# A two-layer hybrid decoder: 27 filler products of TensorE taken out

## What was changed

The 8 products at the start become one, which reads the same operands. The 4 and the 16 products in the transition from layer 0 to layer 1 go away. No wait and no other instruction changes.

```diff
                 if l == 0:
                     pe.wait_ge(filler_set, 1)
-                    keep_busy(filler[:, 0:P], filler[:, P:5 * P], 8)
+                    pe.matmul(ps[1], filler[:, 0:P], filler[:, P:5 * P], start=True, stop=True)
                 first_columns(0)
                 if l:
-                    keep_busy(ident16, some_ones, 4)
                     pe.wait_ge(xt_read, 2)
                     unit_of_tile(0, 0)
                     unit_of_tile(1, 0, ms=(0,))
...
                 for p in range(4):
                     pair(last, p, final=True)
                 scatter(4 * octets, 0, 4 * octets + 1)
-                if l + 1 < layers:
-                    keep_busy(ident16, some_ones, 16)
                 pe.reg_add(before_dp, before_dp, 2 * octets)
```

## What the kernel has to compute

```python
D_MODEL = 1024; SEQ = 256; DEPTH = 2; N_EXPERTS = 64; TOP_K = 8; D_EXPERT = 256

def reference(x, w_in, ...):
    for l in range(DEPTH):
        y = token_mixer(x, w_in[l], ...)      # x @ w_in, four mixers side by side, @ w_out
        x = layer_norm(ALPHA * x + y, ln1_g[l], ln1_b[l])
        y = moe(x, router_w[l], ...)          # 64 experts, 8 of them for each token, and a shared one
        x = layer_norm(ALPHA * x + y, ln2_g[l], ln2_b[l])
    return x
```

## Where the time went without the edit

| | before |
|---|---|
| time, median of 3 runs (lowest to highest) | 1332.7 us (1332.25 to 1333.11) |
| the profiled execution: time, span | 1332.62 us, 1330.4 us |
| mean granted clock of TensorE | 0.996 |
| PE busy | 1309.3 us (98%) |
| VectorE, ScalarE busy | 614.3 us (46%), 291.7 us (22%) |
| chain that ended last, by engine | PE 89%, DMA 6%, DVE 3% |
| all idle time of PE that the waits name, longest | 2.8 us, at the start, for the first load |
| input tiles of `X`, 512 KB each | 3.8 us from issue to landing (median) |

### Profiler output for the unedited kernel

The page is one execution under the profiler, slowest core; times in us unless marked ns, Lnnn a source line. Parts: engine busy times, 40 slices in busy tenths (PEclk is TensorE's granted clock), DMA queues, the critical chain, the costliest instruction groups (busy, mean ns, idle before and its releaser), DMA issues.

```text
span 1330.4 us, 17612 instructions
## 1 busy us (share of the span) xinstructions
PE 1309.3 (98%) x6134; PEld 633.1 (48%) x6134; DVE 614.3 (46%) x1355; ACT 291.7 (22%) x560; POOL 0.2 (0%) x4
## 2 busy tenths in 40 slices
PE   8999999999999999999999999999999999999996
PEld 7645443444434443444386464444434444443432
DVE  3456663344434434344454667444434533344435
ACT  3233211111111111111242342111111111121112
POOL 0000000000000000000000000000000000000000
PEclk9999999999999999999999999999999999999998
DMA  6733849999999999999747337699999999999994
GB/s 247 300 128 154 324 149 415 407 414 413 413 413 414 415 413 413 413 414 415 298 161 301 127 145 278 231 411 412 412 414 414 414 413 413 413 415 414 414 413 167
DMA packets 95900, 457.46 MB, mean 344 GB/s; under 512 B 6240, under 2 KB 6640, under 8 KB 76272
## 3 DMA queue, kind: packets, MB, share of 16 engines
q1 hardware_dynamic: 95248, 454.76, 85.5%
q10 hardware_dynamic: 608, 2.11, 0.4%
HBM read 455.79 MB, written 1.06 MB: 343 GB/s over the span
## 4 chain that ended last, share of the span: by engine, by line
PE 89%; DMA 6%; DVE 3%; SPq 1%; issue 1%; ACT 0%; DVEq 0%
PE ps L953 31%; PE ps L895 9%; PE ps L992 8%; PE psA L992 7%; PE ps L765 7%; PE psA L911 6%; DMA wbuf<-in_exp_w_up 5%; PE ps L759 4%; PE psA L807 4%; PE psA L830 2%; PE ps L911 2%; PE psA L970 2%; PE ps L719 1%; DMA stage<-in_w_in 1%; PE psA L920 1%
## 5 line engine op out<-in xcount | busy, mean ns | idle before, releaser
L953 PE MATMUL ps<-wbuf,XT 128*64 128x512 f32 x1024 | 230.7, 592 | 1.6 <-DMA wbuf<-in_exp_w_up 1.6
L953 PE MATMUL ps<-wbuf,misc 128*64 128x512 f32 x1024 | 230.7, 592 | 0.0
L1763 DVE SCALAR_TENSOR_TENSOR misc<-misc,ps 128x256 f32<-128x256 f32 x64 | 30.8, 481 | 379.6 <-ACT misc L1248 379.6
L953 PEld LDWEIGHTS ps<-wbuf,XT 128*64 128x64 f32 x1024 | 73.3, 137 | 148.7 <-issue 143.8
L953 PEld LDWEIGHTS ps<-wbuf,misc 128*64 128x64 f32 x1024 | 73.4, 137 | 145.1 <-issue 145.0
L895 PE MATMUL ps<-SelR,X 128*128 128x512 f32 x512 | 129.7, 404 | 0.2
L1298 DVE TENSOR_TENSOR ACC<-ACC,psA 128x512 f32<-128x512 f32 x189 | 123.7, 682 | 1.4 <-DVE shift L1812 0.2
L992 PE MATMUL ps<-wbuf,misc 128*64 128x512 f32 x512 | 124.0, 605 | 0.0
L992 PE MATMUL psA<-wbuf,misc 128*64 128x512 f32 x512 | 120.7, 592 | 0.0
L911 PE MATMUL psA<-Y,SelT 128*128 128x512 f32 x384 | 116.5, 412 | 0.2 <-DVEq L1827 0.2
L1248 ACT ACTIVATE misc<-ps 128x256 f32<-128x256 f32 x64 | 24.6, 385 | 407.9 <-PE ps L953 407.9
(11 more groups left out here) (287 smaller groups left out, 1121.7 us busy)
## 6 DMA issues: line engine op xcount, KB each, us to landing
wbuf<-in_exp_w_gate SPq DMA_DIRECT2D x128, 1024.0 KB, 15.3
wbuf<-in_exp_w_up SPq DMA_DIRECT2D x128, 1024.0 KB, 18.5
wbuf<-in_exp_w_down SPq DMA_DIRECT2D x64, 2048.0 KB, 17.1
stage<-in_w_in SPq DMA_DIRECT2D x12, 2048.0 KB, 8.3
stage<-in_w_out SPq DMA_DIRECT2D x8, 1024.0 KB, 6.6
rowp<-in_rows SPq DMA_DIRECT2D x4, 1024.0 KB, 7.3
stage<-in_w_in SPq DMA_DIRECT2D x2, 1024.0 KB, 5.4
rowp<-decay_rows ACTq DMA_DIRECT2D x4, 512.0 KB, 9.5
```

The source lines that it names most:

```text
L953: mm = pe.matmul(ps[0][64 * e:64 * e + CAP, :], XG[k][:, CAP * (2 * p + e):CAP * (2 * p + e + 1)], wgu[b][:, e, :, k, :], start=(k == 0), ...
L1763: dve.scalar_tensor_tensor(Hh, HS, gslot, ps[0][:, F:2 * F], ALU.mult, ALU.mult)\
```

## Timing with the edit

The kernel needs nearly the same time, 0.3% more.

| | before | after |
|---|---|---|
| time, median of 11 runs (lowest to highest) | 1332.24 us (1330.83 to 1333.17) | 1336.20 us (1333.34 to 1338.40) |
| ratio | | 1.003, 95% interval 1.0022 to 1.0037 |
| the profiled execution: time, span | 1332.62 us, 1330.4 us | 1336.2 us, 1334.1 us |
| mean granted clock of TensorE | 0.996 | 0.993 |
| PE busy, matmuls | 1309.3 us, 6134 | 1308.5 us, 6107 |

The kernel became slower by 4.0 us, 0.30%. TensorE has 27 products fewer, and is busy for almost as long: what was taken out came back as slower products elsewhere. The granted clock is a share of full speed, 2.4 GHz. In the kernel before it reads 1.00 until 1320.6 us, and 0.50 from there to the end, which makes the mean 0.996; the kernel after has such an end too (from 1324.9 us), and a second stretch at 0.50 between the layers.

A forecast was written before the change was run, and what follows sets the result against it. TensorE was taken as bound by others where the change acts, waiting for loads, ScalarE and VectorE; direct saving 0. Adding 1.1 us for the start and 1.1 for the transition to 1332.7 gave 1334.9 us, range 1332.5 to 1338.2.

The forecast's parts named there:

- two outcomes: Whole kernel: with the clock's fall and a slow start 1337.3 us; with neither, time unchanged.
- the removed products saved nothing directly: Start and transition: the removed products only fill TensorE's waits, so taking them out gives a direct sum of 0.
- The fall of the clock in the transition: Layer 0 to 1: idle TensorE drops to half clock, costing 2.6 us; chance a little under one half, mean 1.1 us.
- the 16 and the 4 were priced as one: Transition: one clock-fall cost, 2.6 us, for removing both sets, with no separate price for either.
- The start, where 8 products became 1: Start: transposes and perhaps part of the 32 products run at half clock; second unit 0.5 to 2 us later, middle 1.1.
- the earlier transposes pay for most of their slowness: Start: without the 7 products the transposes begin before 6.16 us, which pays for most of their half-clock running.

## Review

### Why the prediction was right, and where it was off

**The cause of the result.** The kernel is 4.0 us slower (1332.24 to 1336.20 us) chiefly because TensorE's granted clock falls to 0.50, 1.2 GHz, in the transition between the layers once nothing fills its waits. In the trace after the change it stays there from 662.7 to 672.9 us; the eight first transposes of layer 1 take 1.97 us instead of 1.15 and the 32 projection products behind them 5.95 instead of 3.84, together 2.9 us, all on the chain that ended last. With the transition's 20 fillers alone taken out the kernel took 1335.28 us against 1332.54, 2.7 us more, with the same picture.

**The forecast time and its odds.** The forecast was 1334.9 us, 2.2 us more than before, and the loss was 4.0 us. It was a mean over two outcomes: 1.1 us for the start, and for the transition 2.6 us with a chance of a little under one half. With the clock holding, that working gives 1332.7 + 1.1 = 1333.8 us, with it falling 1336.4, and 1336.20 was measured: the outcome that it held the less likely. So too with its chances: 0.57 for a time within 0.2% and 0.40 for one more than 0.2% slower, and 0.30% slower was measured. The range, 1332.5 to 1338.2 us, took in both outcomes, so that the time fell into it says little for the working.

**That the removed products saved nothing directly: right.** They had filled waits for ScalarE's scaled tile and for VectorE's copy. Without them those waits are 3.99 and 1.56 us instead of 0.52 and 0.70, and the work on either side starts no earlier against the last `scatter`.

**The fall of the clock in the transition: right as a mechanism, and its chance was the step that failed.** The prediction gave it a little under one half and so booked 1.1 us for it. In all five profiled kernels that lack the 16 full-width products (the changed one, and four in which other fillers were kept, put back or made 8 columns wide), the clock fell, though not always for the same time: 10.3 and 10.2 us with nothing in their place, 6.8 us with products of 8 columns, 3.4 us twice with the 4 products kept. In the three with the 16 it never did. Nor was it peculiar to the one profiled execution: the mean granted clock was 0.993 or 0.994 in all 11 executions of the changed kernel, and 0.996 or 0.997 in all 54 of the kernel before that ran beside the experiments. Its size, once it falls, was put at 2.6 us (1.1 for the transposes, 1.5 for the projection); measured were 0.8 and 2.1, together 2.9. The transposes cost less than their double, and the projection more, since the clock came back only some 4.5 us into it.

**That the 16 and the 4 were priced as one: a step too coarse.** Taken out alone the 16 cost 0.8 us (1333.38 against 1332.54 us, interval -0.02% to 0.16%), the 4 nothing (1332.28 us), both together 2.7 us. The 16 prevent the fall. The 4 shorten it, to 3.4 us in the trace: they make TensorE work through the 1.56 us in which VectorE copies, at half rate, and end as the copy ends, so that they delay nothing; the clock is back 0.2 us into the projection, whose 32 products take 3.91 us. Put back into the changed kernel, the 4 alone brought its excess from 4.0 to 1.9 us.

**The start, where 8 products became 1: 1.1 us was the middle of the forecast, and 0 to 1.6 us is what the traces show.** In three traces with 1 product at the start, the first 128x256 products begin at 21.06, 21.88 and 22.34 us; with the 8 kept, between 20.68 and 21.09 us. That the earlier transposes pay for most of their slowness was right: they start at 4.69 us instead of 6.16 and take 1.97 instead of 1.20, and the projection begins at 9.15 instead of 9.02. What varies is whether the clock is up by then: with the change at the start alone its first 32 products took 3.84 us in the profiled run, and the wait for the load of the second part's weights, 0.91 us, took up what was left. That kernel took 1332.99 us against 1332.54, an interval that holds zero (-0.05% to 0.13%). The start's share of the 4.0 us is thus not settled by timing; the rest, 4.0 - 2.9, is 1.1 us. The two changes alone add up to 0.45 + 2.7 = 3.2 us, and the intervals, each about 1.2 us to either side, do not tell this from 4.0. Of the 1.6 us lost at the start of the profiled run after the change, 0.9 are left when layer 0 ends: before, TensorE waited 0.48 us for the last expert weights of the layer, and in the slower run it does not, so the products behind them start at 648.58 instead of 647.65, where those ahead of them had started at 645.14 instead of 643.57.

**Is it the clock, or that instructions stand there?** With the 20 fillers kept but 8 columns wide, their stream of products and weight loads intact, the kernel took 1334.80 us against 1331.94, and the clock fell. So instructions and weight loads that merely stand there do not hold it. The 16 wide fillers kept the array busy for 3.63 us and the 16 thin ones for 0.56; whether the columns moved or the time filled is what counts, no run here separates.

**Beside the Trainium skill.** "TensorE: Matmul & The Clock Gate", in its section "What's actually happening", has the throttled clock as the default, and activity as what releases it, and lists two states. By that, the fillers buy the full clock for whatever follows them, and the traces agree: in slices of one microsecond all eight read 0.50 or 1.00, and never a value between except where an edge lies. The section "Wait — 56ns, not 53.3ns?" of the same page gives 426.7 ns from start to start for a product of 512 columns at 1.2 GHz; the 8 of the start before the change agree: their weight loads start at 3.17, 3.60, 4.03 and 4.45 us, 0.43 us apart.

### What to carry to other kernels

A filler product costs nothing as long as it ends before the wait that it fills, at the half clock too, and its worth must be read behind it: in the length of the same products at the full clock and at half. Read the granted clock in slices of one microsecond across every stretch in which TensorE waits a few microseconds, and count the products behind it that lie on the chain. Fillers are not additive: one set can keep the clock up and the next matter only where the first is missing, so take them out one by one and together before calling either useless.

### What the runs showed of the hardware

The clock fell at no fixed distance from TensorE's last product: in the kernel after, that product ended at 660.9 us and the clock fell at 662.7, 1.7 us later, while TensorE stood idle; with only the 16 out it ended at 660.1 and the clock fell at 664.3, 4.2 us later, when TensorE had been working again for 0.2 us. A wait of 1.56 us alone, with work at full width before it, left the clock at 1.00 in the kernel with only the 4 out.

The granted clock of the profile did not show the slow start. It reads 1.00 from 4 to 8 us in the kernel after, where eight transposes took 1.97 us that take 1.15 us at full clock in the transition before the change. Between the layers, where the trace holds a fall and a rise, the granted clock and the lengths of the products agree (0.50 with 1.97 us, 1.00 with 1.15). At the start the length of a known product is the better gauge.
